# Latent-attention heads: values as the stationary operand in alternating column halves, a fold per four query tiles

## What was changed

In the latent heads alone, the operands of the weighing trade places: the 64 value columns are the weights and the transposed exponentials (128 columns) are streamed. Even key tiles go to rows 0 to 63 of the output bank, odd ones to rows 64 to 127, so each query tile leaves two partial sums, transposed, on top of each other. After four query tiles ACT copies the bank (128x512) to SBUF, and TensorE "folds" it: four products with a constant of two stacked 64x64 identities, which transposes back and adds both halves. DVE then scales from the folded bank, twice a head. Outputs alternate between banks 6 and 7 every four steps, and the fold and the side work take the bank that is not in use; in two of every four latent steps TensorE weighs before its side work. GpSimd's gate product of a latent head comes two steps later. The constant `fold` takes the place of most of `minus_half`, which shrinks to one column.

```diff
         def pe_weigh(l, i):
...
-            if q == 0:
-                claim(6)
-                if kind == "mla":
-                    pe.wait_ge(*v_scaled.by(l, NT - 1))
+            bank = out_bank(i)
+            if q % 4 == 0 and (q == 0 or kind == "mla"):
+                claim(bank)
+            if q == 0 and kind == "mla":
+                pe.wait_ge(*v_scaled.by(l, NT - 1))
             pe.wait_ge(*copied(l, i))
             for j in range(n):
-                last = mm(ps[:, 6, q * HV:(q + 1) * HV], turned_weights(i)[:, j * P:(j + 1) * P],
-                          v[:, t0 + j, hd * HV:(hd + 1) * HV], j == 0, j == n - 1)
+                weights, values = turned_weights(i)[:, j * P:(j + 1) * P], v[:, t0 + j, hd * HV:(hd + 1) * HV]
+                if kind == "mla":
+                    last = mm(ps[64 * (j % 2):64 * (j % 2) + HV, bank, (q % 4) * P:(q % 4 + 1) * P], values, weights, j < 2,
+                              j >= n - 2)
+                else:
+                    last = mm(ps[:, bank, q * HV:(q + 1) * HV], weights, values, j == 0, j == n - 1)
...
+        def act_out_copy(l, H, n):
+            act.wait_ge(*weighed.by(l, NT * H + 4 * n + 3))
+            if n or HEADS[H] != ("mla", 0):
+                act.wait_ge(*folded.by(l, H if n else H - 1, 1 - n))
+            fn(o_rows[:, :], ps[:, 6 + n, :], ACT.Copy).then_inc(*o_copied.done(l, H, n))
+
+        def pe_fold(l, H, n):
+            bank = put_side("fold", l, H, n)
+            pe.wait_ge(*o_copied.by(l, H, n))
+            for c in range(4):
+                last = mm(ps[:, bank, c * HV:(c + 1) * HV], o_rows[:, c * P:(c + 1) * P], fold[:, :])
+            last.then_inc(*folded.done(l, H, n))
+            bank_free[bank] = o_moved.by(l, H, n)
...
+            if kind == "mla":
+                out, src = ot[:, half, four, :], ps[:, side_bank["fold", l, H, n], 0:4 * HV].rearrange("p (t d) -> p t d", d=HV)
+                dve.wait_ge(*folded.by(l, H, n))
...
+        side_bank, free_bank = {}, [7]
+
+        def out_bank(i):
+            return 6 + (i % NT // 4 if kind_of(i) == "mla" else 0)
+
+        def put_side(*part):
+            side_bank[part] = 6 if part[0] == "na" and part[2:] == (0, 0) else free_bank[0]
+            claim(side_bank[part])
+            return side_bank[part]
...
-            for i in range(N_STEP + 3):
+            for i in range(N_STEP + 7):
+                free_bank[0] = 13 - out_bank(i - 3)
                 if i < N_STEP:
                     pe_scores(l, i, (0,))
+                if folded_at(i):
+                    pe_fold(l, *folded_at(i))
                 if kind_of(i - 2):
                     pe_turns(l, i - 2)
                 if kind_of(i) == "diff":
                     pe_scores(l, i, (1,))
-                next(beside, None)
+                if i < MLA0 or i % 4 < 2:
+                    next(beside, None)
                 if kind_of(i - 3):
                     pe_weigh(l, i - 3)
+                if i >= MLA0 and i % 4 >= 2:
+                    next(beside, None)
+            free_bank[0] = 7
+
+        def folded_at(i):
+
+            if i % 4 != 2 or i < MLA0 + NT:
+                return None
+            return i // NT - 1, i % NT // 4
+
+        def out_of_four(i):
+
+            if i % 4 != 3 or i < MLA0 + 4:
+                return None
+            return (i // NT, 0) if i % NT == 7 else (i // NT - 1, 1)
```

More of the change, by code:

```diff
@@ L195, in build @@
         o_moved, o_pool, o_summed, gated = steps("o_moved"), steps("o_pool"), steps("o_summed"), steps("gated")
+        o_copied, folded = steps("o_copied"), steps("folded")
         g_turned, g_hi_done, g_parted, added = steps("g_turned"), steps("g_hi_done"), steps("g_parted"), steps("added")
@@ L217, in build @@
         rows, neg = sb("rows", 3.875, [P, NROWS]), sb("neg", 4.625, [P, LAYERS, 16])
-        minus_half, trig = sb("minus_half", 4.75, [P, P]), sb("trig", 5.25, [P, 2, NT, HROPE])
+        minus_half, fold = sb("minus_half", 5.1875, [P, 1]), sb("fold", 4.75, [P, HV])
+        trig = sb("trig", 5.25, [P, 2, NT, HROPE])
+        o_rows = sb("o_rows", A0 + 35, [P, HALF])
         ROPED = ("mla_q", "mla_k", "diff_q", "diff_k")
@@ L264, in build @@
         m_ssq, m_t = sb("m_ssq", SM, [P, NT, 2 * GROUP]), sb("m_t", SM + 0.1875, [P, NT, 2 * GROUP])
-        m_sq, m_sk, m_sp = (sb(f"m_{n}", SM + 0.375 + 0.09375 * j, [P, NT, GROUP]) for j, n in enumerate(("sq", "sk", "sp")))
+        m_sq, m_sk, m_sp = (sb(f"m_{n}", kb, [P, NT, GROUP]) for n, kb in (("sq", SM + 0.375), ("sk", 5.0), ("sp", 5.09375)))
         g3 = [sb(n, kb, [P, DT, S], F32R) for n, kb in (("g_hi", H0), ("g_lo", H0 + 32))]
@@ L417, in sp_consts @@
             sp.e.dma_start(ident[:, :], A["ident"]).then_inc(*consts_in.done("ident"))
+            sp.e.dma_start(fold[:, :], A["fold"]).then_inc(*consts_in.done("fold"))
             sp.e.dma_start(trig[:, :, :, :], A["trig"]).then_inc(*consts_in.done("trig"))
@@ L753, in pool_root @@
             pool.wait_ge(*pool_now[0])
-            pool.e.tensor_tensor(out, out, minus_half[:, 0:out.shape[-1]], ALU.pow).then_inc(*pool_done(of, *key))
+            pool.e.tensor_tensor(out, out, minus_half[:, 0:1].to_broadcast([P, out.shape[-1]]), ALU.pow).then_inc(*pool_done(of, *key))
         def pool_square(l, n, src, width):
@@ L1045, in pe_weigh @@
-            last.then_inc(*weighed.done(l, i))
-            if q == NT - 1:
-                bank_free[6] = o_moved.by(l, i // NT)
-        def dve_finish(l, H):
+                weights, values = turned_weights(i)[:, j * P:(j + 1) * P], v[:, t0 + j, hd * HV:(hd + 1) * HV]
[4 more added lines that the diff above has]
+                    last = mm(ps[:, bank, q * HV:(q + 1) * HV], weights, values, j == 0, j == n - 1)
@@ new lines, in pe_weigh @@
+            last.then_inc(*weighed.done(l, i))
+            if kind == "mla" and q % 4 == 3:
+                bank_free[bank] = o_copied.by(l, i // NT, q // 4)
+            elif kind != "mla" and q == NT - 1:
+                bank_free[bank] = o_moved.by(l, i // NT, 1)
+        def act_out_copy(l, H, n):
[3 more added lines that the diff above has]
+            fn(o_rows[:, :], ps[:, 6 + n, :], ACT.Copy).then_inc(*o_copied.done(l, H, n))
@@ L1051, in dve_finish @@
+        def pe_fold(l, H, n):
[5 more added lines that the diff above has]
+            bank_free[bank] = o_moved.by(l, H, n)
+        def dve_finish(l, H, n):
             kind, hd = HEADS[H]
-            half = hd % 2
-            out, src = ot[:, half, :, :], ps[:, 6, :].rearrange("p (t d) -> p t d", d=HV)
+            half, four = hd % 2, slice(4 * n, 4 * n + 4)
@@ L1054, in dve_finish @@
             if H >= 2:
                 dve.wait_ge(*gated.by(l, H - 2))
-            dve.wait_ge(*weighed.by(l, NT * H + NT - 1))
+            if kind == "mla":
+                out, src = ot[:, half, four, :], ps[:, side_bank["fold", l, H, n], 0:4 * HV].rearrange("p (t d) -> p t d", d=HV)
+                dve.wait_ge(*folded.by(l, H, n))
+            else:
+                four = slice(0, NT)
+                out, src = ot[:, half, :, :], ps[:, 6, :].rearrange("p (t d) -> p t d", d=HV)
+                dve.wait_ge(*weighed.by(l, NT * H + NT - 1))
@@ L1057, in dve_finish @@
             if kind == "diff":
-                dve.e.tensor_copy(out, src).then_inc(*o_moved.done(l, H))
+                dve.e.tensor_copy(out, src).then_inc(*o_moved.done(l, H, n))
                 return
             dve.wait_ge(*inverted.by(l, "head", H))
-            tt(out, src, rs[:, half, :, 0:1].to_broadcast([P, NT, HV]), ALU.mult).then_inc(*o_moved.done(l, H))
+            tt(out, src, rs[:, half, four, 0:1].to_broadcast([P, out.shape[1], HV]), ALU.mult).then_inc(*o_moved.done(l, H, n))
@@ L1074, in pool_finish_square @@
             out = ot[:, HEADS[H][1] % 2, :, :]
-            pool.wait_ge(*o_moved.by(l, H))
+            pool.wait_ge(*o_moved.by(l, H, 1))
             pool.wait_ge(*pool_now[0])
@@ L1090, in pool_finish @@
             else:
-                pool.wait_ge(*o_moved.by(l, H))
+                pool.wait_ge(*o_moved.by(l, H, 1))
             pool.wait_ge(*pool_now[0])
             pool.e.tensor_tensor(gate, gate, out, ALU.mult).then_inc(*pool_done(gated, l, H))
-        def side_bank(hd, n):
-            return 6 if (hd, n) == (0, 0) else 7
+        side_bank, free_bank = {}, [7]
[5 more added lines that the diff above has]
+            return side_bank[part]
         def pe_na_side(l, hd, n):
-            bank = side_bank(hd, n)
-            claim(bank)
+            bank = put_side("na", l, hd, n)
             pe.wait_ge(*prep_scaled.by(l, "na", 1))
@@ L1109, in act_na_side @@
             q, k = slice(0, NA_D), slice(NA_D, P)
-            gain, cols, bank = neg[:, l, NA_GAIN:NA_GAIN + 1], slice(n * HALF, (n + 1) * HALF), side_bank(hd, n)
+            gain, cols, bank = neg[:, l, NA_GAIN:NA_GAIN + 1], slice(n * HALF, (n + 1) * HALF), side_bank["na", l, hd, n]
             if hd >= 2:
@@ L1147, in pe_diff_side @@
```

(75 more changed lines are left out.)

## What the kernel has to compute

```python
def blocked_attention(q, k, v, scale):
    ...
    def one(qi):                       # 128 queries at a time
        s = jnp.einsum('bqhd,bkhd->bhqk', qi, k, preferred_element_type=jnp.float32) * scale
        p = jax.nn.softmax(s, axis=-1)
        return jnp.einsum('bhqk,bkhe->bqhe', p.astype(v.dtype), v)
...
o_mla = blocked_attention(q, k, v_mla, MLA_QK ** -0.5).reshape(B, S, MLA_WIDTH)
...
y = jnp.concatenate([o_mla * jax.nn.silu(g_mla),
                     o_na * jax.nn.silu(g_na),
                     o_d * jax.nn.silu(g_diff)], axis=-1) @ w_out
```

## Baseline

| What | Value |
|---|---|
| median of three executions | 3295.62 us |
| profiled execution, its own time | 3295.75 us |
| span of its profile | 3294.0 us |
| PE busy | 3078.0 us (93%), 16496 matmul instructions |
| PEld (weight loads) busy | 2574.0 us (78%) |
| DVE / ACT / POOL busy | 1736.0 / 1145.6 / 388.2 us |
| weighing in latent heads, `ps<-v_mla,pt` | 1536 matmuls, 182.2 us busy |
| chain that ended last | PE 78%, DVE 9%, ACT 8% |

### Its profile

The page is one execution under the profiler, slowest core; times in us unless marked ns, Lnnn a source line. Parts: engine busy times, 40 slices in busy tenths (PEclk is TensorE's granted clock), DMA queues, the critical chain, the costliest instruction groups (busy, mean ns, idle before and its releaser), DMA issues.

```text
span 3294.0 us, 39617 instructions
## 1 busy us (share of the span) xinstructions
PE 3078.0 (93%) x16496; PEld 2574.0 (78%) x16496; DVE 1736.0 (53%) x2555; ACT 1145.6 (35%) x2003; POOL 388.2 (12%) x330
## 2 busy tenths in 40 slices
PE   5999999899998999998999998999778999999996
PEld 3998877788976988877798876776556888887885
DVE  7124467767665133577757634999554233333344
ACT  2222466653322222557653322233332111112232
POOL 0042023421000060024320000000000000000000
PEclk7999999899999999999999998999689999999998
DMA  5111100000242111100000121110032111112112
GB/s 228 47 45 48 51 30 1 1 1 14 90 152 88 45 52 36 54 20 1 1 13 2 63 97 39 29 50 22 1 108 66 52 51 45 47 49 80 50 47 74
DMA packets 50706, 163.85 MB, mean 50 GB/s; under 512 B 8272, under 2 KB 11872, under 8 KB 48480
## 3 DMA queue, kind: packets, MB, share of 16 engines
q1 hardware_dynamic: 50528, 161.33, 14.6%
HBM read 144.53 MB, written 16.78 MB: 49 GB/s over the span
## 4 chain that ended last, share of the span: by engine, by line
PE 78%; DVE 9%; ACT 8%; issue 2%; DMA 1%; POOL 0%; SPq 0%; DVEq 0%; ACTq 0%; POOLq 0%
PE ps L357 73%; PE ps L372 6%; ACT e L375 3%; DVE at_nm L941 2%; ACT pt L375 1%; DMA wa<-ada 1%; DVE acc_mod L384 1%; DVE x L384 0%; DVE na_s L934 0%; ACT na_k L375 0%; ACT stk L375 0%; DVE na_q L384 0%; DVE na_kl L384 0%; ACT na_s L375 0%; DMA w_raw<-w_out 0%
## 5 line engine op out<-in xcount | busy, mean ns | idle before, releaser
L375 ACT ACTIVATE w_hi<-w_raw 128x1024 fp32r<-128x1024 f32 (+3 forms) x155 | 150.4, 971 | 841.7 <-PE ps L357 817.4
L378 DVE TENSOR_TENSOR w_lo<-w_raw,w_hi 128x1024 fp32r<-128x1024 f32 (+3 forms) x155 | 176.5, 1139 | 435.3 <-ACT w_hi L375 435.0
L375 ACT ACTIVATE e<-ps,at_nm 128x1024 f32<-128x1024 f32 x224 | 249.4, 1114 | 356.6 <-DVE at_nm L941 329.1
L357 PE MATMUL ps<-h_hi,w_hi 128*128 128x512 f32 x1040 | 329.1, 398 | 45.6 <-DVE h_lo L378 23.5
L357 PE MATMUL ps<-w_hi,h_hi 128*128 128x512 f32 (+3 forms) x1024 | 356.8, 348 | 2.5 <-ACT lat_sq L375 1.7
L357 PE MATMUL ps<-w_lo,h_hi 128*128 128x512 f32 (+3 forms) x1024 | 354.1, 346 | 0.0
L357 PE MATMUL ps<-w_hi,h_lo 128*128 128x512 f32 (+3 forms) x1024 | 354.0, 346 | 0.0
L941 DVE TENSOR_REDUCE at_nm<-ps 128x1 f32<-128x1024 f32 x224 | 268.7, 1217 | 138.9 <-PE ps L357 137.9
L357 PE MATMUL ps<-h_lo,w_hi 128*128 128x512 f32 x1040 | 323.0, 392 | 0.0
L357 PE MATMUL ps<-h_hi,w_lo 128*128 128x512 f32 x1040 | 322.4, 391 | 0.0
L357 PE MATMUL ps<-stk,stk 96*128 96x512 f32 x832 | 256.8, 428 | 20.9 <-ACT stk L375 14.2
(11 more groups left out here) (352 smaller groups left out, 5172.8 us busy)
## 6 DMA issues: line engine op xcount, KB each, us to landing
wa<-ada SPq DMA_DIRECT2D x16, 1536.0 KB, 7.3
w_raw<-w_up SPq DMA_DIRECT2D x44, 512.0 KB, 3.5
w_raw<-w_out SPq DMA_DIRECT2D x24, 512.0 KB, 4.4
x_all<-x SPq DMA_DIRECT2D x24, 512.0 KB, 2.9
wd<-w_down SPq DMA_DIRECT2D x44, 256.0 KB, 2.6
na_bias<-na_bias SPq DMA_DIRECT2D x12, 768.0 KB, 4.2
x<-xT SPq DMA_DIRECT2D x16, 512.0 KB, 7.8
w_raw<-w_g SPq DMA_DIRECT2D x16, 512.0 KB, 3.5
```

Source lines behind the costliest of these rows:

```text
L357: return pe.e.matmul(out, lhsT, rhs, start=start, stop=stop)
L375: return act.e.activation(out, in_, func, **kw)
L378: return dve.e.tensor_tensor(out, a, b, op)
```

## On the chip

The edit hardly moved the run time (-0.44%).

The changed kernel takes 3280.17 us (median of five, 3276.05 to 3283.55) against 3296.34 us for the kernel before; the ratio is 0.9956, 95% interval 0.9945 to 0.9967, that is 11 to 18 us less, 14.5 us by the ratio. The profiled execution took 3277.48 us, its span is 3275.7 us.

A forecast was written before the change was run, and what follows sets the result against it. TensorE was taken to set the pace through the latent heads. Terms: -92 weighing, +22 folds, +10 switches, +4 tail, +6 DVE waits, sum -50, with vanished waits about -54 us: 3241 us, range 3220 to 3266.

The forecast's parts named there:

- TensorE sets the pace of the latent heads, and a shorter weighing shortens the step: Latent heads: TensorE busy 181.82 of 185.50 us; a 4.05 us step loses 0.96, 92 us over 96 steps.
- The two halves overlap, a pass costs 52 ns: Latent weighing: alternating halves run together at 52 ns a pass, so sixteen passes take about 0.83 us, not 1.79.
- the rival in which they do not overlap: Latent weighing: passes still cost 112 ns, nothing saved, 42 us added, near 3338 us; chance of slower by over 0.2%: 0.06.
- The other reading behind this step: Transposes: a pass streaming 128 columns through the whole array costs 125 ns, taken to show that the halves run together.
- Switching costs 0.1 us a step, 10 us: Latent steps: switching the array between whole and halves twice a step, estimated at 0.1 us a step, adds 10 us.
- The GLA row: GLA stage profile: 64 passes in alternating halves, 128 columns streamed, take 3.34 us, 52 ns each, at clock 1.00.
- A fold costs 0.9 us, 22 us in all: TensorE, latent heads: 24 folds of 8 passes at 112 ns, 0.9 us each, add 22 us.
- The copy, fold and finish behind the last head cost 2 us a layer, 4 us: Behind the last latent head: copy, fold and finish add about 2 us a layer, 4 us.
- Waits on DVE return 6 us, some 4 at head changes vanish: Latent heads: in-order DVE waits take back 3 us a layer, 6 us; vanishing head-change waits move -50 to about -54.
- the wide scaling: DVE scaling the second group, 738 to 770 us: 23.41 us of work in 32, where TensorE would need only about 25.

## Looking back

### Why the prediction had the direction right and the size wrong

The forecast was 3241 us (3220 to 3266), 54 us below the kernel before; the kernel takes 3280 us, 14.5 us below by the ratio. The step that failed is the price put on switching TensorE's array between the whole and the half-column form, 0.1 us a step: it measured 0.37. The waits for DVE, put at 2 us net, were too small as well.

**The main cause.** In the changed kernel the weighing of the latent heads loads 64 columns of weights, into one half of the array's columns and the other in turn; scores, transposes and folds use the whole array. TensorE's weight loads stand idle each time that it goes from the one form to the other, and the latent loop goes there and back once in each of its 96 steps. The trace of the changed kernel shows 0.17 us of idle loads at either side and 0.37 us in all per round trip, 96 x 0.37 = 36 us. With a second round trip added in 72 of the steps, and no work added, the kernel took 3294.99 us, ratio 1.0014 to the kernel before where the changed kernel has 0.9956, and a plain step grew from 3.50 to 3.80 us. With whole-array weights in the weighing and the folds kept the idle time vanished, a pass cost 0.112 us as before the change, and the step was 4.05 us, exactly that of the kernel before. The Trainium skill, TensorEngine Tiling (Array Packing), Key Properties, says that changing the tiling mode drains TensorE; this trace agrees, with loads idle for 0.17 us on each side.

**Step by step.**
- *TensorE sets the pace of the latent heads, and a shorter weighing shortens the step.* Right: a plain step went from 4.05 to 3.50 us.
- *The two halves overlap, a pass costs 52 ns, as in the GLA stage, a run of 64 such passes later in the kernel.* Right: 0.85 us for 16 passes, 53 ns, though the GLA passes use 64 rows of the array and these use 128. With the halves used one after the other and not in alternation a pass took 84 ns and the kernel 3312.53 us, so the rival in which they do not overlap was real in kind. The other reading behind this step did not bear it out: a transpose pass of 125 ns loads 128 columns of weights, so it cannot give the price of a pass in one half. Of the fall from 112 to 53 ns, 28 come with the shorter load and 31 with the alternation.
- *Switching costs 0.1 us a step, 10 us.* This is the term that failed: 0.37 us a round trip, 36 us, 26 more than forecast. It was an estimate with no row behind it. The GLA row could not show it, because its 64 passes go in and out of the form once, and TensorE waits for other engines at both ends.
- *A fold costs 0.9 us, 22 us in all.* Right: 0.85 us. With one of its four products left the kernel took 3262.98 us, 13.5 less than the changed kernel by the ratios, about the 24 x 6 x 0.107 = 15 us of the passes left out.
- *The copy, fold and finish behind the last head cost 2 us a layer, 4 us.* Right in size: from the end of the last weighing to the transposes of the output projection behind it, 1.8 us more in layer 0 and 1.9 in layer 1, and that holds one of the 12 folds of each layer.
- *Waits on DVE return 6 us, some 4 at head changes vanish.* Mis-sized: about 12 us of new waits came, and 2.4 vanished (two steps a layer in which TensorE had waited for its output bank). TensorE's wait for the query and key parts that DVE writes grew from 1.8 to 4.0 us in layer 0; the trace shows side work behind the weighing there, where nothing covers its way through ACT and DVE. With whole-array weights, at the pace of the kernel before, the step with this wait was as long as in the changed kernel (6.31 and 6.27 us, 5.62 before the change), so it is not the pace that made it. The wait for the rotated queries grew from 1.2 to 2.2 us, and this one went with the pace: in the same run that step was 5.54 us, 6.87 in the changed kernel and 5.88 before. The forecast named the wide scaling; with those operations cut to 4 columns the kernel took 3269.98 us, 8 less by the ratios, of which by the step lengths about 3 is an estimate for the cut itself.

**A term that the forecast did not have: the clock.** In layer 1 the clock fell behind two of the waits, in this one profile:

```profile
1698.00:1707.00 9.00, 7.01 (x69) 5.78 (x67) 6.68 (x8) 4.15 (x7) 3.46 (x4) 1.00 0.11 24
1707.00:1710.00 3.00, 2.83 (x8) 2.17 (x9) 0.85 (x3) 0.00 (x0) 0.00 (x0) 0.57 0.71 285
```

TensorE's loads had stood idle for 2.40 us, and then the granted clock was 0.57 over the next 3 us, near the lower of its two levels (1.2 GHz), and the six score matmuls took 2.73 us in place of 1.66. The like wait in layer 0 was followed by clock 1.00. The two stretches cost 5 us. With DVE's wide scaling cut short, such a stretch came in layer 0 as well; with the second round trip added, in neither layer. What decides it is open.

**Terms together**, in the order of the forecast: 53 us won by the steps (90 by the passes less 36 for the switches), 19 for the 22 folds inside the stages, 4 for the two tails with their folds, 9 in waits net of those that vanished, 5 by the clock. That is 16 us less, where 14.5 (11 to 18) was measured. The forecast had 92 by the passes less 10 for the switches, 22 for folds, and 4 + 6 - 4 = 6 for tail, waits and vanished waits together. Of the 40 us between forecast and result, 26 are switches and some 12 waits and clock.

How the new waits divide is settled only in part: the order of side work and weighing was not tried the other way.

### What to carry to other kernels

Price a change of the array's form by the number of times it happens, not by the passes inside it: here 16 short passes saved 0.94 us and the way in and out took 0.37 of it. A rate read from a long run of such passes does not show the entry and the exit. So group more work of the same form between two switches, or count what these runs show, 0.3 to 0.4 us for each round trip. And when the engine that sets the pace gets faster, look at which work used to cover a chain through other engines; keeping that work behind the chain's start is the remedy that suggests itself, not tried here. Before a difference of a few microseconds is put down to an edit, look at the granted clock behind the longest waits: a stretch at half clock cost 1.6 us or more here, as much as the narrow scaling was worth in a layer.

### What was not expected of the hardware

Three prices of one float32 pass that streams 128 columns, from 16 passes in a row each: 0.112 us with 128 columns of weights (1.79 / 16), 0.084 with 64 columns in the same half as its neighbour (1.34 / 16), 0.053 with 64 columns in alternating halves (0.85 / 16). With 128 columns of weights it made no difference whether 64 or 128 were streamed: the step was 4.05 us in the kernel before and in the kernel with whole-array weights. So it is not the streaming that sets that price. The Trainium skill, TensorE: Matmul & The Clock Gate, LDWEIGHTS (loading the stationary operand), gives the time of a load as its columns divided by 1.2, in ns; an estimate by it is 107 for 128 columns and 53 for 64. The first and the last price agree within 5%, and the 0.084 lies above it, so there something other than the load holds the pass.

The idle time on going into the half-column form depends on what runs before it: after the transposes, which stream 128 columns, the loads stood idle 0.17 us, after side products that stream 192 columns 0.23, and straight after the score matmuls, which stream 512, 0.36.

```profile
697.52 0.43 PEld L360 LDWEIGHTS ps<-w_uk,lat_t 128*128 128x128 f32 x2
698.18 0.85 PEld L360 LDWEIGHTS ps<-pt,v_mla 128*64 128x64 f32 x16 [0.23 <-issue]
```

Not all of the 0.36 is a price: in the step with the second round trip the loads of the transposes that follow took 0.86 us in place of 1.02, and the step grew by 0.30.
